# Mixture-of-experts stage of a decoder layer: 64-token blocks, plain float32 products on both column halves, a ring of two experts' weights

**Profile.** One profiled execution on the slowest core, in us unless ns is written; L12 is line 12 of the kernel. 1 busy time (PEld: TensorE's weight loads), 2 busy tenths in 40 slices (PEclk: granted clock), 3 DMA queues, 4 the chain that ended last, 5 costly groups with the idle time before them and its releaser, 6 DMA issues.

```text
span 1571.1 us, 26976 instructions
## 1 busy us (share of the span) xinstructions
PE 1516.7 (97%) x9227; PEld 1341.4 (85%) x9228; DVE 942.6 (60%) x1171; ACT 805.3 (51%) x1059; POOL 356.2 (23%) x396
## 2 busy tenths in 40 slices
PE   7999999999999999998999899999999999999986
PEld 7998998899999899997886788888888888888864
DVE  6325324522335336284665799898986686678957
ACT  5128315612922222353223387888866575678843
POOL 0550082055042000000000253323322222223210
PEclk9999999999999999999999899999999999999998
DMA  6221311222162663573531699999997696699958
GB/s 221 72 66 41 95 52 52 78 85 82 49 217 89 183 116 119 192 225 93 191 130 56 221 371 381 373 379 376 383 390 242 246 386 240 249 363 366 380 228 326
DMA packets 166405, 329.99 MB, mean 210 GB/s; under 512 B 18063, under 2 KB 63417, under 8 KB 165817
## 3 DMA queue, kind: packets, MB, share of 16 engines
q1 hardware_dynamic: 152456, 300.21, 54.4%
q0 software_dynamic: 11568, 20.28, 4.2%
q10 hardware_dynamic: 2304, 8.46, 1.4%
HBM read 300.27 MB, written 49.97 MB: 223 GB/s over the span
## 4 chain that ended last, share of the span: by engine, by line
PE 49%; DVE 2%; ACT 1%; DMA 1%; issue 1%; ACTq 0%; POOLq 0%; DVEq 0%
PE psum L2239 24%; PE psum L2271 12%; PE psum L2136 7%; PE psum L2222 2%; PE psum L2130 1%; PE psum L2248 1%; PE psum L2159 1%; PE psum L2147 0%; DVE expert_lo L2023 0%; DMA expert_rows<-block_out,block_out_rows 0%; DMA expert_raw<-in_w_down_dram 0%; DMA block_rows<-moe_input,slot_table 0%; DVE first_rows L2115 0%; DVE first_rows L2112 0%; ACT square_junk L1878 0%
## 5 line engine op out<-in xcount | busy, mean ns | idle before, releaser
L2023 DVE TENSOR_TENSOR expert_lo<-expert_raw,expert_hi 128x2048 fp32r<-128x2048 f32 x190 | 425.0, 2288 | 73.8 <-ACT expert_hi L1811 73.7
L1811 ACT CAST expert_hi<-expert_raw 128x2048 fp32r<-128x2048 f32 x190 | 350.7, 1903 | 33.8 <-issue 16.7
L719 PE MATMUL psum<-w_hi,h_T_hi 128*128 128x256 f32 (+1 forms) x792 | 228.6, 289 | 3.1 <-DVE h_T_lo L579 2.4
L2239 PE MATMUL psum<-expert_hi,block_T_hi 128*128 128x512 f32 x576 | 228.1, 396 | 2.4 <-DVE block_T_lo L2036 2.4
L2239 PE MATMUL psum<-expert_hi,block_T_lo 128*128 128x512 f32 x576 | 225.3, 391 | 0.0
L2239 PE MATMUL psum<-expert_lo,block_T_hi 128*128 128x512 f32 x576 | 224.7, 390 | 0.0
L719 PE MATMUL psum<-w_hi,h_T_lo 128*128 128x256 f32 (+1 forms) x792 | 221.9, 280 | 0.0
L719 PE MATMUL psum<-w_lo,h_T_hi 128*128 128x256 f32 (+1 forms) x792 | 221.9, 280 | 0.0
L719 PEld LDWEIGHTS psum<-w_hi,h_T_hi 128*128 128x128 f32 (+1 forms) x792 | 140.1, 177 | 10.3 <-issue 4.5
L719 PEld LDWEIGHTS psum<-w_lo,h_T_hi 128*128 128x128 f32 (+1 forms) x792 | 140.3, 177 | 2.4
L719 PEld LDWEIGHTS psum<-w_hi,h_T_lo 128*128 128x128 f32 (+1 forms) x792 | 140.2, 177 | 2.5
(11 more groups left out here) (305 smaller groups left out, 2834.4 us busy)
## 6 DMA issues: line engine op xcount, KB each, us to landing
expert_raw<-in_w_gate_dram SPq DMA_DIRECT2D x64, 1024.0 KB, 9.9
expert_raw<-in_w_up_dram SPq DMA_DIRECT2D x64, 1024.0 KB, 8.5
expert_raw<-in_w_down_dram SPq DMA_DIRECT2D x64, 1024.0 KB, 9.3
w_raw<-in_w_in_dram SPq DMA_DIRECT2D x21, 1024.0 KB, 6.4
gate_logits<-gate_logits_out ACTq DMA_DIRECT2D x16, 516.0 KB, 2.6
gate_logits_even<-gate_logits SPq DMA_DIRECT2D x8, 516.0 KB, 4.3
gate_logits_odd<-gate_logits SPq DMA_DIRECT2D x8, 516.0 KB, 4.4
x_in<-in_x_prompt_dram SPq DMA_DIRECT2D x8, 512.0 KB, 5.0
```

Of the source, the lines that this page charges most:

```text
L719: m = nc.tensor.matmul(dst, st, mv, start=(k == 0 and n == 0), stop=(k == KD - 1 and n == 2))
L1811: nc.scalar.copy(weh[:, u], wraw[:, SLOT[u]]).then_inc(s_uh[m], 1)
L2023: nc.vector.tensor_tensor(wel[:, u], wraw[:, SLOT[u]], weh[:, u].bitcast(F32), ALU.subtract).then_inc(s_ul[m], 1)
L2239: m = nc.tensor.matmul(bank(m_), x_, w_, start=(u == 0 and k == 0 and i == 0), stop=(u == 1 and k == 3 and i == 2))
```

**Timings so far.**

| what | value |
|---|---|
| time, median of 3 | 1572.29 us |
| span of the profiled execution | 1571.1 us |
| TensorE busy | 1516.7 us (97%) |
| VectorE busy | 942.6 us (60%) |
| ScalarE busy | 805.3 us (51%) |
| GpSimd busy | 356.2 us (23%) |
| moved by DMA | 329.99 MB, 210 GB/s over the span |
| gate and up matmuls | 576 of each of the three kinds |
| VectorE's low part of one unit | 190 times, 2.288 us each |
| ScalarE's high part of one unit | 190 times, 1.903 us each |

**Reference program.**

```python
grp = argmax(hf @ w_group_router + b)
top_val, top_idx = top_k(expert_logits_of(grp), 2)
gates = p_grp * softmax(top_val)
for each expert e, over the tokens xb that chose it:
    hid = silu(xb @ w_gate[e]) * (xb @ w_up[e])
    ys = hid @ w_down[e]
out[token] = sum over its 2 experts of gate * ys[token]
y = rms_norm(x + out) * final_norm_g
```

**Change tried.** Blocks have 64 tokens instead of 128. A row of 1024 is gathered as two half rows of 512 into the two halves of the partitions, so that a block is still 128 partitions. The rows are stored with even and odd channels apart, and a unit of weights holds 256 channels of both gate and up. Every product is one plain float32 matmul with 64 columns of stationary data; two of them, for the left and right half of the output channels, go to columns 0 to 63 and 64 to 127 of the array, and to the lower and upper half of the partitions of one PSUM bank. The high and low parts are gone. Weights land in a ring of two experts (even and odd); when a block is fresh, VectorE copies the four gate and up units and ScalarE the two down units from the ring to the place TensorE reads. The store of the token rows writes with a stride, and the tables of the routing are wider (64 blocks instead of 48 at most).

```diff
 DE = 512
-BLK = 128
+BLK = 64
 NBMAX = NE + 2 * TOK // BLK
+MAXB = -(-TOK // BLK)
+UN = 6
 NONE = 1 << 12
@@ -1427,11 +1429,18 @@
-        rc_at = (top - 3328) // 64 * 64
-        wraw_at = rc_at - UN * 2048 * 4
-        wraw = nc.alloc_sbuf_tensor_at("expert_raw", [P, UN, 2048], F32, offset=wraw_at)
+        HALF = 512
+        ew_at = hh_at + 1920
+        wraw_at = ew_at + 19 * 8192
+        rc_at = wraw_at + UN * 8192
         assert r5.at <= wraw_at
+        ew = nc.alloc_sbuf_tensor_at("expert_weights", [P, 19 + UN, 2048], F32, offset=ew_at)
+        SET_AT = (19, 6)
+        wk = nc.alloc_sbuf_tensor_at("expert_now", [P, UN, 2048], F32, offset=ew_at)
+
+        def slot(u):
+            return (u + 2) % UN
+
         rc = Region(rc_at)
         cbef = rc("before", [P, P])
...
@@ -1516,23 +1532,21 @@
-        weh = ra("expert_hi", [P, UN, 2048], F32R)
-        rows_at = ra.at
-        xTh = ra("block_T_hi", [P, KD, P], F32R)
-        xTl = ra("block_T_lo", [P, KD, P], F32R)
-        sil = ra("silu_gate", [P, DE])
-        hid = ra("hidden", [P, DE])
-        hTh = ra("hidden_T_hi", [P, 4, P], F32R)
-        hTl = ra("hidden_T_lo", [P, 4, P], F32R)
-        wel = Region(raw_at, r1_at)("expert_lo", [P, UN, 2048], F32R)
+        rq = Region(ew_at + 12 * 8192, r1_at)
+        xT = rq("block_T", [P, 4, P])
+        sil = rq("silu_gate", [P, DE // 2])
+        hid = rq("hidden", [P, DE // 2])
+        hT = rq("hidden_T", [P, 2, P])
         r7 = Region(r1_at, wraw_at)
...
-        yb = r7("block_out", [P, D])
+        xg = r7("block_rows", [P, 2, HALF])
+        yb = r7("block_out", [P, HALF])
         idx = r7("block_tokens", [P, 1], I32)
         odx = r7("block_out_rows", [P, 1], I32)
         tab = r7("slot_table", [P, 2 * NBMAX], I32)
         tbf = r7("second_choice", [P, NBMAX])
+        tb2 = r7("half_rows", [P, NBMAX])
+        h2_half = h2_d.rearrange("t (two c) -> (t two) c", two=2)
+        ys_half = ys_d.rearrange("t (two c) -> (t two) c", two=2)
...
@@ -1616,6 +1625,21 @@
             else:
                 with eng.If(eng.value_load(blk[0:1, 1, bass.ds(b, 1)], min_val=0, max_val=1) > 0):
                     yield
+
+        def set_of(eng, b):
+
+            if isinstance(b, int) and b == 0:
+                return SET_AT[0]
+            return eng.value_load(blk[0:1, 2, bass.ds(b, 1)], min_val=min(SET_AT), max_val=max(SET_AT))
+
+        def take_unit(eng, copy, u, b):
+
+            e, at = expert_of(eng, b), set_of(eng, b)
+            eng.wait_ge(s_ui[u], (32 if u < 4 else 16) * (e + 1))
+            if later(b, 1):
+                eng.wait_ge(s_um[u], b)
+                eng.wait_ge(s_bt, 1)
+            copy(wk[:, u], ew[:, bass.ds(at + slot(u), 1)].rearrange("p o n -> p (o n)")).then_inc(s_uc[u], 1)
 
         def over_blocks(eng, body):
 
...
                     sp.wait_ge(s_h2o[i], 16 * len(range(i, TILES, 2)))
-                def load(e, halves):
-                    for u in halves:
-                        sp.wait_ge(s_ul[u // 2], 2 * e - 1 + u % 2)
-                        load_half(sp, u, e)
-
-                load(1, range(1))
+                landed, taken = sp.alloc_register("units_landed"), sp.alloc_register("units_taken")
+
+                def load(e, units, odd, again=True):
+                    for u in units:
+                        if odd or again:
+                            sp.reg_mov(landed, (32 if u < 4 else 16) * e)
+                        if again:
+                            sp.reg_mov(taken, e - 1)
+                        if odd or again:
+                            sp.wait_ge(s_ui[u], landed)
+                        if again:
+                            sp.wait_ge(s_uc[u], taken)
+                        load_unit_of(sp, u, e, SET_AT[odd])
+
                 sp.wait_ge(s_tb, 1)
                 sp.wait_ge(s_xg, 16)
-                load(1, range(1, 2))
-                for u in range(4, UN):
-                    load_half(sp, u, 0)
-                load(1, range(2, 4))
-                with sp.Fori(2, NE) as e:
-                    load(e, range(4))
-                    load(e - 1, range(4, UN))
-                load(NE - 1, range(4, UN))
+                load(0, range(4, UN), 0, again=False)
+                sp.wait_ge(s_sq5, 2 * TILES)
+                load(1, range(2), 1, again=False)
+                load(2, range(4), 0)
+                load(1, range(4, UN), 1, again=False)
+                with sp.Fori(3, NE - 1, 2) as e:
+                    for n in range(2):
+                        load(e + n, range(4), 1 - n)
...
@@ -2015,41 +2031,32 @@
-                def split_lo(m, b):
-                    with if_fresh(dve, b):
-                        e = expert_of(dve, b)
-                        for u in (2 * m, 2 * m + 1):
-                            dve.wait_ge(s_uh[m], 2 * e + 1 + u % 2)
-                            nc.vector.tensor_tensor(wel[:, u], wraw[:, SLOT[u]], weh[:, u].bitcast(F32),
-                                                    ALU.subtract).then_inc(s_ul[m], 1)
+                def rows_copy(b):
+                    dve.wait_ge(s_xT, b + 1)
+                    nc.vector.tensor_copy(xT[:].rearrange("p k q -> p (k q)"), bank(2)).then_inc(s_xc, 1)
 
                 def hidden(b):
                     dve.wait_ge(s_si, b + 1)
-                    dve.wait_ge(s_um[1], 2 * b + 2)
                     if later(b, 1):
                         dve.wait_ge(s_hT7, b)
-                    nc.vector.tensor_tensor(hid[:], bank(1), sil[:], ALU.mult).then_inc(s_hd, 1)
-                def rows_lo(b):
-                    for half in range(2):
-                        dve.wait_ge(s_xh, 2 * b + half + 1)
-                        nc.vector.tensor_tensor(
-                            xTl[:, 4 * half:4 * half + 4].rearrange("p k q -> p (k q)"), bank(2 + half),
-                            xTh[:, 4 * half:4 * half + 4].rearrange("p k q -> p (k q)").bitcast(F32),
-                            ALU.subtract).then_inc(s_xl, 1)
-
-                def hidden_lo(b):
-                    dve.wait_ge(s_th, b + 1)
-                    nc.vector.tensor_tensor(hTl[:].rearrange("p k q -> p (k q)"), bank(4),
-                                            hTh[:].rearrange("p k q -> p (k q)").bitcast(F32),
-                                            ALU.subtract).then_inc(s_tl, 1)
+                    nc.vector.tensor_tensor(hid[:], bank(0)[:, DE // 2:DE], sil[:], ALU.mult).then_inc(s_hd, 1)
+
+                def hidden_copy(b):
+                    dve.wait_ge(s_hT7, b + 1)
+                    nc.vector.tensor_copy(hT[:].rearrange("p k q -> p (k q)"), bank(4)[:, 0:2 * P]).then_inc(s_hc, 1)
 
                 def block_table():
...
 
+                def take_gate_up(b):
+                    with if_fresh(dve, b):
+                        for u in range(4):
+                            take_unit(dve, nc.vector.tensor_copy, u, b)
+
                 def body(b, even, odd):
+                    take_gate_up(b)
+                    rows_copy(b)
                     if later(b, 1):
-                        split_lo(0, b)
                         hidden(b - 1)
-                    else:
-                        split_lo(1, 0)
-                    rows_lo(b)
-                    if later(b, 1):
-                        split_lo(1, b)
-                        hidden_lo(b - 1)
-                        split_lo(2, b - 1)
+                        hidden_copy(b - 1)
                     else:
                         block_table()
                         gates()
                 last2 = over_blocks(dve, body)
-
...
@@ -2217,61 +2213,48 @@
                 def rows_T(b, buf):
                     pe.wait_ge(s_xg, 16 * b + 16)
                     if later(b, 1):
-                        pe.wait_ge(s_xl, 2 * b)
-                    for k in range(KD):
-                        m = nc.tensor.transpose(bank(2 + k // 4)[:, (k % 4) * P:(k % 4 + 1) * P],
-                                                xg[:, buf, k * P:(k + 1) * P], ident[:])
+                        pe.wait_ge(s_xc, b)
+                    for k in range(4):
+                        m = nc.tensor.transpose(bank(2)[:, k * P:(k + 1) * P], xg[:, buf, k * P:(k + 1) * P], ident[:])
                     m.then_inc(s_xT, 1)
 
-                def gate_up(m_, b):
+                def gate_up(b):
                     e = expert_of(pe, b)
-                    if later(b, 1):
-                        pe.wait_ge((s_si, s_hd)[m_], b)
-                    for u in range(2):
-                        pe.wait_ge(s_ul[m_], 2 * e + 1 + u)
-                        if m_ == 0:
-                            pe.wait_ge(s_xl, 2 * b + 1 + u)
-                        for k in range(4):
-                            cols = slice(512 * k, 512 * k + 512)
-                            h_, l_ = weh[:, 2 * m_ + u, cols], wel[:, 2 * m_ + u, cols]
-                            xh, xl = xTh[:, 4 * u + k], xTl[:, 4 * u + k]
```

(131 more changed lines are left out.)

83 lines of the change are left out of this document (31 added, 52 removed).

**Predicted.** The prediction took TensorE to bound the expert stage, with transfers close behind at 565 us: 49 blocks of 12 us are 588 us, 49 us less than before. It predicted 1522 us, between 1485 and 1580 us.

**Outcome.** Faster: a run takes 1.8% less time than it did.

The changed kernel takes 1544.26 us (median of four runs, 1541.75 to 1546.89) against 1572.34 us before: a ratio of 0.9818, 95% interval 0.9804 to 0.9832, 28 us less. The interval excludes 1, so the gain is real, but at 1.8% it is under the 2% from which a change is called faster here.

The account below looks back on a forecast made before the run.

Parts of the forecast that it names:

- Products on the two halves overlap: Expert stage: plain float32 products alternating between array halves overlap, 0.45 us per 512-column product, 10.8 us for 24.
- A block of 12 us, 49 blocks: Expert stage: products, transposes and waiting make 12 us a block; about 49 blocks take 588 us, 49 us less.
- The half microsecond of waiting: Expert stage, each block: 0.5 us while VectorE copies the last gate and up unit and rows, then forms hidden rows.
- Transfers are close behind: Expert stage: about 195 MB of weights and 17 MB of token rows need 565 us; gain not much above 70 us.
- a stall at single-block experts costs a little: Expert stage: experts with only one block stall at a small cost, for which no separate size was given.
- The full rate of the DMA engines: Expert stage transfers: 330 GB/s at a share of 0.88 means 375 GB/s at full use.
- The splits that go give nothing themselves: Expert stage: removed splits, about 16 us of VectorE per expert, were hidden behind TensorE and give no gain.

**Why the prediction was right on the direction and too high on the gain.**

The prediction was 1522 us, 50 us less than before, with a range of 1485 to 1580 us. The kernel took 1544 us, 28 us less. That the miss is only 22 us is in part luck: the waits and slower matmuls cost 53 us, about which the prediction said little, while the products came out 21 us better than forecast and 11 us more came from places that it did not count. Its chances were 0.80 for faster and 0.04 for no change; a gain of 1.8% lies at the border of the two.

**Products on the two halves overlap: right.** The prediction took 0.45 us for a plain product of 512 columns on alternating halves, from an earlier stage of the kernel before, in which plain products of 128 columns alternate between the halves and followed each other at 0.13 us where a quarter of the 0.86 us of a full-width product is 0.215 us. It was 0.439 us for gate and up and 0.447 us for down, half of 0.86. With the products of one half issued all before those of the other, and nothing else changed, the kernel took 1843.8 us, and a block 18.5 instead of 11.56 us. The overlap is what makes the change a gain. The Trainium skill gives column tiling with an LHS free dimension (here the columns of stationary data) of 64 as 2x (TensorEngine Tiling (Array Packing), "When to Use Tiling"). The trace agrees: 0.439 us against 0.86 us a product, and two weight loads of 64 columns per 0.43 us where the kernel with the halves kept apart has one.

**A block of 12 us, 49 blocks: right.** 49 blocks ran, at 11.56 us. The blocks of the expert stage together fell from 637 to 566 us, 70 us, where the prediction had 588 us and 49 us less. The half microsecond of waiting that it put on each block for the copies did not show where TensorE sets the pace: VectorE copies a unit in 1.23 us, and halving all copies moved the kernel by 2.4 us.

**Transfers are close behind, "a stall at single-block experts costs a little": this step failed.** The prediction held one total against another, 565 us of transfer against 588 us of products, and took the larger. The two are not spread alike. An expert with one block needs 16.2 us of transfer for 11.56 us of products, and the experts 0 to 8 all have one; experts 16 to 23 have 21 blocks, 243 us of products for 130 us of transfer, and with two places in the ring the transfers cannot run ahead by more than two experts, so the DMA share falls to 0.74. Shown by two runs: with half of the weight bytes from the third expert on, the kernel took 1509.7 us, 35 us less than the change, and with all bytes and only the order of the experts changed, so that crowded and single ones alternate, 1513.9 us, 30 us less. The stage takes 619 us, 53 us more than its 49 blocks; 34 us of that went with half the bytes, and 30 us with the order alone, so at least 30 us are this unevenness, and the 4 us between the two are not told apart. The other 19 us lie at the ends of the stage and stayed in the run with half the bytes; in the trace the largest piece is a wait of 9.85 us for the second expert's weights behind the first block, followed by products at the lower clock. No run took this part away, so its split is only read from the trace.

**The full rate of the DMA engines: mis-sized.** The prediction took 375 GB/s from the last stretch of the kernel before (330 GB/s at a share of 0.88). In the changed kernel they moved 406 GB/s over the stage's first 258 us at a share of 1.02, against 377 GB/s at the same share before. At 406 GB/s the 212 MB of the prediction are 522 us and not 565. The gate and up weights now come as 4 KB pieces, two rows together, instead of 2 KB, and the packets fell from 166,405 to 133,091 for the same 330 MB. The kernel before has both sizes side by side: from 884 to 1139 us a packet of 2 KB took 91.0 ns on average (29,994 of them) and one of 4 KB 165.1 ns (8,441), 22.5 and 24.8 bytes per ns. With every byte moved at the second pace the 377 GB/s would be some 402 (an estimate), so the piece size accounts for nearly all of the difference; no run changed it alone.

**The splits that go give nothing themselves: right.** VectorE and ScalarE work 282 and 301 us less, and hardly any of it was on the path before, when TensorE was busy for 639 of the stage's 643 us. The stage before was 6 us longer than the prediction's 637: TensorE did wait, for 4 us, and the first block's products ran slower.

**What was not in the prediction:** those 6 us that the stage before had lost over its 36 blocks, 3 us by an earlier first matmul, and 2 us behind the last one.

The main cause of the outcome, then: the paired products take 70 us off TensorE, and 53 us come back as waits and slower matmuls, where there had been 6; 30 to 34 of the 53 come because the demand for weights is uneven and the ring is only two experts deep. The start and the end of the stage add 5 us. 70 - 53 + 6 + 5 is 28 us, as measured.

**What to carry to other kernels.**

When two resources are nearly balanced over a stage, the larger total is only a lower bound on the time: hold the two against each other item by item, with the depth of the buffer between them, and if the order of the items is free, alternate the ones that are heavy on either side. It gave 30 us here for no extra work. And a chain of waits names what came last, not what the time was spent on: before a wait is priced by its length, look at what else ran under it. A small matmul that already stands elsewhere in the kernel in the same form is a good source for what a new one will cost.

**What the runs showed of the hardware.**

A plain float32 product is recorded as two passes, each with a weight load of its own, 0.43 us for 512 columns. The weight loads show overlap between the column halves pass by pass: even with all left products of a block ahead of all right ones, about 3.5 passes overlapped at each switch from left to right, 3.0 us a block.

The waits for weights cost TensorE its clock as well. After 4.19 us of idleness the 16 gate and up products of one block took 9.72 us instead of 7.09, and after 1.48 us they did not suffer (timeline of TensorE, changed kernel):

```profile
1004.36 0.69 PE L2240 MATMUL psum<-ident,hidden 128*128 128x128 f32 x2 [4.19 <-DVE hidden L2042]
1005.30 9.72 PE L2231 MATMUL psum<-expert_now,block_T 128*64 128x512 f32 x32 [0.25 <-issue]
...
1020.67 0.44 PE L2240 MATMUL psum<-ident,hidden 128*128 128x128 f32 x2 [1.48 <-DVE hidden L2042]
1021.62 7.09 PE L2231 MATMUL psum<-expert_now,block_T 128*64 128x512 f32 x32 [0.51 <-issue]
```

In the windows the granted clock was 0.50 at first, the 1.2 GHz level, and back near full within the same products:

```profile
1005.30:1008.00 2.70, 2.70 (x8) 0.87 (x10) 0.21 (x1) 2.03 (x2) 0.27 (x1) 0.50 1.02 410
1010.00:1015.00 5.00, 5.00 (x23) 1.44 (x19) 2.45 (x2) 0.00 (x0) 0.00 (x0) 0.94 1.03 410
```

The 2.6 us lost there should have cost nothing, since the transfers set the pace of that stretch; no run tested it. The slow start of the second block at 899 us is of the same kind.
